# The row norm of x: token-major tiles against transposed rows

### Which function is being tuned?

```python
def encoder_layer(x, g_attn, w_in, ...):
    hn = rmsnorm(x, g_attn)          # x * rsqrt(mean(x*x, -1) + EPS) * g
    proj = hn @ w_in                 # (1024, 1024) @ (1024, 1952)
    qa, ka, va, c_q, c_kv, k_rope = jnp.split(proj, splits, axis=-1)
    qa = rope(qa.reshape(b, s, N_HEADS_A, HEAD_DIM_A))
    ka = rope(ka.reshape(b, s, N_HEADS_A, HEAD_DIM_A))
    o_a = dilated_attention(qa, ka, va).reshape(b, s, WIDTH_A)
    ...                              # o_b: latent attention from c_q, c_kv, k_rope
    x = x + jnp.concatenate([rmsnorm(o_a, g_out_a), rmsnorm(o_b, g_out_b)], axis=-1) @ w_o
    u = depthwise_conv(rmsnorm(x, g_ffn) @ w_up, w_conv, b_conv)
    gate, val = u[..., :D_FF], u[..., D_FF:]
    return x + (jax.nn.silu(gate) * val) @ w_down

def trunk(x):                        # one layer, then the final norm;
    ...                              # run for x_prompt and for x_sample
```

### What does the change do?

The token-major read of x for the norm is taken out, with `x_squares`, `x_rms` and the tiles `xt`. ScalarE squares each transposed tile `xs` right after splitting it (`sq`, two buffers); GpSimd adds the squares of the eight tiles of a half into `acc`; `spread(h)` is now one product of a matrix of ones with half of `acc`, which gives the sum of squares of every token on every partition. ScalarE takes the root of it (`srow`), VectorE the reciprocal and multiplies it into the tables. For v and c, `token_squares` makes the same sums with tokens on partitions, by eight products with a column of ones after `qk_unit(1, 1)`; `token_rms` and `x_rrms` follow from that. A ring slot `xs` comes free when `at_lo` and the square have both been taken from it.

```diff
+        acc = place("acc", [P, S], F32, R_Q + 24)
+        sq = [place(f"sq{i}", [P, H], F32, R_Q + 28 + 2 * i) for i in range(2)]
+        srow = place("srow", [P, S], F32, R_Q + 40)
...
                 free(sp, s_alo, g - 5)
+                free(sp, s_xsq, g - 5)
                 h, k = n // NK, n % NK
                 sp.dma_start(xs[g % 6][:], x_t[k * P:(k + 1) * P, s * S + h * H:s * S + h * H + H]).then_inc(s_xs[g % 6], 16)
-
-            def load_xt(s, t):
-                if s == 0:
-                    free(sp, s_xss, t - 1)
-                    i = t % 2
-                else:
-                    sp.wait_ge(s_xss, 8 * s + t)
-                    i = 1
-                sp.dma_start(xt[i][:], x_v[s * NT + t]).then_inc(s_xt[i], 16)
...
-            load_xt(0, 0)
-            load_xt(0, 1)
...
-                    if s + 1 < N_SEQ and c < NT:
-                        load_xt(s + 1, c) if c else sp.dma_start(xt[1][:], x_v[(s + 1) * NT]).then_inc(s_xt[1], 16)
...
                 def spread(h):
-                    pe.wait_ge(s_xrs, s + 1)
-                    for t in range(4 * h, 4 * h + 4):
-                        mm = pe.matmul(pair[3][:, t * P:(t + 1) * P], xrs[:, t:t + 1].to_broadcast([P, P]), idn[:],
-                                       start=True, stop=True)
+                    pe.wait_ge(s_acc, 16 * s + 8 * h + 8)
+                    pe.matmul(pair[3][:, half(h)], one[:, 0:1].to_broadcast([P, P]), acc[:, half(h)],
+                              start=True, stop=True).then_inc(s_bc, 1)
+
+                def token_squares():
+                    pe.wait_ge(s_row, 2 * s + 2)
+                    for t in range(NT):
+                        mm = pe.matmul(pair[3][:, t:t + 1], acc[:, t * P:(t + 1) * P], one[:, 0:1], start=True, stop=True)
                     mm.then_inc(s_bc, 1)
...
                 qk_unit(0, 0)
                 qk_unit(0, 1)
-                if s == 0:
-                    pe.wait_ge(s_idn, 16)
                 free(pe, s_ya, s * NCH * NT)
                 spread(0)
                 qk_unit(1, 0)
                 spread(1)
                 qk_unit(1, 1)
+                token_squares()
+                if s == 0:
+                    pe.wait_ge(s_idn, 16)
...
                 act.activation(at_hi[k][:, half(h)], xs[g % 6][:], ACT.Identity, scale=gat[:, k:k + 1]).then_inc(s_ahi, 1)
-
-            def x_squares(s, t, junk_buf):
-                i = t % 2 if s == 0 else 1
-                act.wait_ge(s_xt[i], 16 * (t // 2 + 1) if s == 0 else 64 + 16 * (t + 1))
-                if t:
-                    act.wait_ge(s_xss, NT * s + t)
-                act.activation(junk_buf[:], xt[i][:], ACT.Square, accum_out=xss[:, t:t + 1]).then_inc(s_xss, 1)
-
-            def x_rms(s):
-                act.wait_ge(s_xss, NT * (s + 1))
-                act.activation(xsd[:], xss[:], ACT.Sqrt, bias=eps[:, 0:1], scale=1.0 / D).then_inc(s_xsd, 1)
+                free(act, s_acc, g - 1)
+                act.activation(sq[n % 2][:], xs[g % 6][:], ACT.Square).then_inc(s_xsq, 1)
+
+            def row_rms(s, h):
+                act.wait_ge(s_bc, 3 * s + h + 1)
+                act.activation(srow[:, half(h)], pair[3][:, half(h)], ACT.Sqrt, bias=eps[:, 0:1], scale=1.0 / D).then_inc(s_row, 1)
+
+            def token_rms(s):
+                act.wait_ge(s_bc, 3 * s + 3)
+                act.activation(xsd[:], pair[3][:, 0:NT], ACT.Sqrt, bias=eps[:, 0:1], scale=1.0 / D).then_inc(s_xsd, 1)
...
-                        x_squares(0, t, junk)
-                    x_rms(0)
                 else:
                     act.wait_ge(s_dn, s * NCH * NT)
                     for n in range(4, 16):
                         x_hi(s, n)
-                for j in range(2, 6):
+                w_hi_split(s, 2)
+                row_rms(s, 0)
+                w_hi_split(s, 3)
+                row_rms(s, 1)
+                token_rms(s)
+                for j in range(4, 6):
...
-                        x_squares(s + 1, c, junk3)
...
-                    x_rms(s + 1)
...
-                    dve.wait_ge(s_bc, 2 * s + h + 1)
+                    dve.wait_ge(s_row, 2 * s + h + 1)
                     dve.wait_ge(s_tabl, 32 * (s + 1))
+                    dve.reciprocal(srow[:, half(h)], srow[:, half(h)]).then_inc(s_rrow, 1)
+                    dve.wait_ge(s_rrow, 2 * s + h + 1)
                     for tab in (cost, sint):
-                        op = dve.tensor_tensor(tab[:, half(h)], tab[:, half(h)], pair[3][:, half(h)], ALU.mult)
+                        op = dve.tensor_tensor(tab[:, half(h)], tab[:, half(h)], srow[:, half(h)], ALU.mult)
                     op.then_inc(s_tabs, 1)
...
-                    x_rrms()
...
                 rope(1)
+                x_rrms()
                 rope(2)
                 w_lo_split(s, 4)
...
-                    dve.wait_ge(s_xsd, s + 2)
-                    dve.reciprocal(xrs[:], xsd[:]).then_inc(s_xrs, 1)
...
+                if s > 0:
+                    pool.wait_ge(s_hs, 16 * s)
+                for n in range(16):
+                    h = n // NK
+                    pool.wait_ge(s_xsq, 16 * s + n + 1)
+                    if n % NK == 0:
+                        pool.tensor_copy(acc[:, half(h)], sq[n % 2][:]).then_inc(s_acc, 1)
+                    else:
+                        pool.wait_ge(s_acc, 16 * s + n)
+                        pool.tensor_tensor(acc[:, half(h)], acc[:, half(h)], sq[n % 2][:], ALU.add).then_inc(s_acc, 1)
...
```

More of the change, by code:

```diff
@@ L73, in encoder_kernel @@
         gat = small("gat", [P, NK], 3552)
-        xss, xsd, xrs = (small(n, [P, NT], 212480 + 32 * i) for i, n in enumerate(("xss", "xsd", "xrs")))
+        xsd, xrs = small("xsd", [P, NT], 212480), small("xrs", [P, NT], 212512)
+        one = small("one", [P, 1], 212544)
         at_hi = [place(f"at_hi{k}", [P, S], F32R, R_X + 8 * k) for k in range(NK)]
@@ L79, in encoder_kernel @@
         xs = [place(f"xs{i}", [P, H], F32, R_REST + 2 * i) for i in range(6)]
-        xt = [place(f"xt{i}", [P, D], F32, R_O + 24 + 4 * i) for i in range(2)]
+        acc = place("acc", [P, S], F32, R_Q + 24)
+        sq = [place(f"sq{i}", [P, H], F32, R_Q + 28 + 2 * i) for i in range(2)]
+        srow = place("srow", [P, S], F32, R_Q + 40)
         w_hi = [place(f"w_hi{i}", [P, NK, P], F32R, R_Q + 8 * i) for i in range(2)]
@@ L174, in encoder_kernel @@
         s_xs = [sem(f"x_rows_landed{i}") for i in range(6)]
-        s_xt = [sem(f"x_tile_landed{i}") for i in range(2)]
         s_ahi, s_alo = sem("x_rows_hi"), sem("x_rows_lo")
-        s_xss, s_xsd, s_xrs, s_bc, s_tabl, s_tabs = sem("x_squares"), sem("x_rms"), sem("x_rrms"), sem("rrms_spread"), sem("rotary_tables_landed"), sem("rotary_tables_scaled")
+        s_xsq, s_acc, s_row, s_rrow = sem("x_squared"), sem("x_squares_added"), sem("row_rms"), sem("row_rrms")
+        s_xsd, s_xrs, s_bc, s_tabl, s_tabs = sem("x_rms"), sem("x_rrms"), sem("squares_summed_by_row"), sem("rotary_tables_landed"), sem("rotary_tables_scaled")
         s_ws = [sem(f"w_tile_landed{i}") for i in range(2)]
@@ L334, in _ @@
                     load_xs(s, n)
-                    if s == 0 and n in (9, 11, 13, 15):
-                        load_xt(0, (n - 5) // 2)
                     if s == 0 and n == 11:
@@ L341, in _ @@
                 if s == 0:
-                    for t in range(6, NT):
-                        load_xt(0, t)
                     sp.dma_start(stk[:], stack_ident).then_inc(s_const, 16)
@@ L1059, in x_lo @@
                                          ALU.mult, ALU.subtract).then_inc(s_alo, 1)
+            dve.memset(one[:], 1.0)
             dve.memset(eps[:], EPS).then_inc(s_eps, 1)
```

### Where does the old version spend its time?

One profiled execution on the slowest core, in us unless ns is written; L12 is line 12 of the kernel. 1 busy time (PEld: TensorE's weight loads), 2 busy tenths in 40 slices (PEclk: granted clock), 3 DMA queues, 4 the chain that ended last, 5 costly groups with the idle time before them and its releaser, 6 DMA issues. The chain is left out here.

```text
span 3035.9 us, 39278 instructions
## 1 busy us (share of the span) xinstructions
PE 2919.5 (96%) x16272; PEld 2553.0 (84%) x16272; DVE 1760.2 (58%) x2521; ACT 1206.9 (40%) x1970; POOL 236.6 (8%) x140
## 2 busy tenths in 40 slices
PE   7969999999999999999999699999999999999998
PEld 6969988989888888888779699899898888888887
DVE  4339967775544544444463499687745454444445
ACT  3127756663422222222221378576624221222222
POOL 0023202200000000000000322122000000000000
PEclk9989999999999999999999899999999999999999
DMA  6222122112012211112151221221121111111111
GB/s 222 74 66 56 33 93 58 55 36 77 28 56 63 70 49 49 56 49 71 48 176 53 70 56 29 96 58 52 36 70 35 49 56 49 42 49 49 49 49 56
DMA packets 159585, 188.96 MB, mean 62 GB/s; under 512 B 20720, under 2 KB 119920, under 8 KB 158896
## 3 DMA queue, kind: packets, MB, share of 16 engines
q1 hardware_dynamic: 159408, 186.44, 20.1%
HBM read 158.88 MB, written 27.26 MB: 61 GB/s over the span
## 5 line engine op out<-in xcount | busy, mean ns | idle before, releaser
L462 PE MATMUL pair<-at_hi,wu_hi 128*128 128x512 f32 x1408 | 549.5, 390 | 5.2 <-DVE at_lo L1048 5.2
L462 PE MATMUL pair<-at_lo,wu_hi 128*128 128x512 f32 x1408 | 549.2, 390 | 0.0
L462 PE MATMUL pair<-at_hi,wu_lo 128*128 128x512 f32 x1408 | 548.8, 390 | 0.0
L1048 DVE TENSOR_TENSOR pt_lo<-pair,pt_hi 128x512 fp32r<-128x512 f32 x512 | 330.0, 686 | 100.6 <-ACT pt_hi L880 100.5
L880 ACT CAST pt_hi<-pair 128x512 fp32r<-128x512 f32 x512 | 275.7, 590 | 166.5 <-PE pair L598 158.9
L1361 DVE TENSOR_TENSOR x<-pair,x 128x1024 f32<-128x1024 f32 x176 | 215.1, 1223 | 180.9 <-PE pair L462 180.2
L462 PEld LDWEIGHTS pair<-at_hi,wu_hi 128*128 128x128 f32 x1408 | 265.0, 188 | 60.7 <-DVE at_lo L1048 5.7
L462 PEld LDWEIGHTS pair<-at_hi,wu_lo 128*128 128x128 f32 x1408 | 265.2, 188 | 55.3
L462 PEld LDWEIGHTS pair<-at_lo,wu_hi 128*128 128x128 f32 x1408 | 265.1, 188 | 54.9
L865 ACT ACTIVATE prob<-pair,nm 128x1024 f32<-128x1024 f32 x256 | 289.4, 1130 | 27.9 <-DVE nm L1190 27.7
L462 PE MATMUL pair<-wd_hi,h_hi 128*128 128x512 f32 x704 | 275.2, 391 | 8.1 <-DVE x L1361 8.1
(11 more groups left out here) (177 smaller groups left out, 5447.2 us busy)
## 6 DMA issues: line engine op xcount, KB each, us to landing
ust<-in_w_up SPq DMA_DIRECT2D x88, 512.0 KB, 3.8
ust<-in_w_down SPq DMA_DIRECT2D x44, 512.0 KB, 4.3
wst<-in_w_qk SPq DMA_DIRECT2D x16, 512.0 KB, 4.7
xs<-in_x_t SPq DMA_DIRECT2D x32, 256.0 KB, 6.6
xt<-in_x_seqs SPq DMA_DIRECT2D x16, 512.0 KB, 3.9
o<-q_rows SPq DMA_DIRECT2D x32, 256.0 KB, 4.1
o<-k_rows SPq DMA_DIRECT2D x32, 256.0 KB, 4.7
x<-in_x_seqs SPq DMA_DIRECT2D x16, 512.0 KB, 4.7
```

The costliest lines, as they stand in the source:

```text
L462: mm = pe.matmul(dst, lhs, rhs, start=(i == 0), stop=(i == n - 1))
L1048: return dve.tensor_tensor(out_, full, hi.bitcast(F32), ALU.subtract)
```

### How long did it take before?

| what | before |
| --- | --- |
| time, median of 3 runs | 3035.39 us (3032.01 to 3037.48) |
| profiled execution, its own time | 3037.73 us |
| span of its profile | 3035.9 us |
| TensorE (PE) busy | 2919.5 us, 96% |
| VectorE (DVE) busy | 1760.2 us, 58% |
| ScalarE (ACT) busy | 1206.9 us, 40% |
| GpSimd (POOL) busy | 236.6 us, 8% |
| DMA moved, 0 to 20 us and 20 to 40 us | 292 and 267 GB/s |
| PE busy in 0 to 20 us and in 20 to 40 us | 10.87 and 13.40 us |
| PE waits for `at_lo`, first 100 us | 15.0 us in 5 waits, the longest 8.4 (the start) |
| PE waits for `x` / for `w_lo`, 1495 to 1600 us | 7.4 us (one) / 4.4 us (two, the longest 3.6) |
| one split `at_hi` of 128x512 on ScalarE, alone | 0.72 us |
| one subtraction of 128x1024 on GpSimd | 2.39 us |

### What was expected?

TensorE, 96% busy, was taken as the bound. First sequence -10 (start) and +10.6 (wait, half clock), second +3.6 (wait) and +3.4 (head): about 7 us slower, so 3042 us, range 3033 to 3050.

### What happened to the run time?

New time over old: 1.0069, so slower.

The changed kernel takes 3056.11 us (median, 3053.76 to 3057.52) against 3034.89 us before (the runs of the table above and one more): a ratio of 1.0069, with a 95% interval of 1.0052 to 1.0087. It is slower, by about 21 us, or 0.7%. The profiled execution took 3053.76 us, with a span of 3052.0 us. It is the shortest of its four, and the profiled one before, with 3037.73 us, was longer than every timed run of that kernel: what is read from these two traces adds up to 16.1 us of loss, not 21.

A forecast was written before the change was run, and what follows sets the result against it.

The forecast's parts named there:

- The gain at the start: First sequence: without token-major x, TensorE runs through and starts its second tile pair at about 36, not 46.1: 10 us gained.
- The new wait in the first sequence: After TensorE's unit (1,1), x_rrms before rope(2) and token_rms before w_hi 4 make TensorE resume 7.2 us later.
- half clock: First sequence, behind the new wait: TensorE runs at about half clock, costing 3.4 us.
- What the order is worth by itself: x_rrms before rope(2), token_rms before w_hi 4: 7.2 + 3.4 us lost in the first sequence, 3.6 in the second.
- The same wait in the second sequence: Before w_lo 4 in the second sequence: 3.6 us more, since 3.6 us were already lost there.
- The step that failed: Head of the second sequence: squares shift the at_lo chain about 2.5 us, 0.9 comes before the last down-products; 3.4 us.

### Why the prediction had the direction right and the size wrong

The forecast was slower by 7 us, to 3042 us, with a range up to 3050 and a chance of 0.5 for slower; its four terms, -10, +10.6, +3.6 and +3.4, add up to 7.6. Measured were 3056.11 us, 21 us more than before. Three of the terms came out near what was forecast, for the reason given; the fourth left out what cost most.

The main cause of the measured loss is that GpSimd's additions and VectorE's splits get in each other's way. VectorE's split of an x tile (its low part, 128x512) takes 1.75 us beside an addition and 0.75 without, its final norm (128x1024) 2.12 and 1.28. At the head of the second sequence VectorE does both in turn, and TensorE only just trails it: this head became 15.1 us longer. With nothing but such additions put into the kernel before, on scratch tiles for which no critical work waits, the kernel lost 13.7 us, and that head became 14.3 us longer. With the additions of the changed kernel cut to one column, it came to 3040.56 us, 4.0 above the kernel before timed beside it, and that head was 2.5 us longer than before.

How they get in each other's way shows where they meet only once: in the kernel with nothing but the additions put in, an addition and a split that started together took 1.26 and 1.85 us, and the split ended 0.55 us after the addition. It took 1.10 us longer than the 0.75 it takes otherwise, most of the length of the addition. Both instructions of VectorE read two tiles from SBUF, the on-chip memory, and so does the addition. The Trainium skill ("SBUF — State Buffer", section "Who interferes with whom") says that a VectorE instruction with two SBUF inputs contends with a GpSimd instruction that reads SBUF, and that the port pair which the two share is an exclusive lock. The trace agrees: the pair took 1.85 us, near the 1.26 + 0.75 of one after the other. What the engines hold meanwhile no trace here shows directly, and no run put the tiles at other addresses.

Point by point:

- The gain at the start was forecast as 10 us, because the first sequence starves for x while 4 MB of token-major x go by. That mechanism was right: the waits of TensorE for x fell from 15.0 us to the first one of 8.5, and the low part of weight tile 2 was ready at 37.95 us in place of 46.1. The term was 8.1 us. Of the rest, 1.2 us are again the additions: they put the splits 1.59 us apart (15 in 23.87 us) where some 1.3 had been counted on, and with them cut to one column ScalarE came to weight tile 2 at 34.48 us in place of 35.64. The other 0.7 us stay open.
- The new wait in the first sequence, where the reciprocal of the token sums stands ahead of a rotation and of the low part of weight tile 4, was forecast as 7.2 us (its four parts add up to 7.3), with 3.4 us of half clock behind it. The wait was right: that low part was ready at 66.68 + 1.2 = 67.9, and TensorE went on 7.25 us after the end of its unit, of which 5.4 were the wait behind the token products. It was granted 0.50 of its clock from 68 to 72 us. Gain and loss together were forecast as 0.6 us lost, and 1.3 were; with 8.1 gained and 7.25 waited, that leaves some 2.1 us for the clock, an estimate, in place of 3.4.
- What the order is worth by itself was priced too high. With the root and the reciprocal of the token sums put behind the work on weight tiles 4 and 5, the kernel took 3049.74 us, 6.4 us under the changed kernel, or 8.0 when each is set against the kernel before timed beside it: not 10.6 in the first sequence and 3.6 in the second. A part of the lateness is not the order's: a wait of 1.7 us for the same weight tile stays, the clock still falls behind it (0.59 from 64 to 68 us), and the token products remain.
- The same wait in the second sequence was forecast as 3.6 us more than before. From weight tile 2 to tile 6 it was 3.5 us, and TensorE went on 7.25 us after the end of its unit there too, as forecast.
- The step that failed is the head of the second sequence, forecast as 3.4 us longer and measured as 15.1. It said: "with squares between, the at_lo chain, which TensorE only just trailed, shifts about 2.5 us, and 0.9 comes before the last down-products." It counted what the squares add to ScalarE's queue, and it had no term for GpSimd's additions beside VectorE: it put an addition at half of the 2.39 us of 1024 columns, and what the two engines cost each other at nothing, without a reason. For what it did count, the size was about right: with the additions cut to one column this head was 2.5 us longer than before. The missing term is the other 12.6. Taking most squares out, with the additions in place, changed the median by 0.8 us, within the spread. The split chain went from 17.8 us (1529.35 to 1547.14) to 28.7 (1533.43 to 1562.09), 10.9 us longer, and TensorE's waits for the splits from 0.6 to 8.6 us. Its wait before the last down-products grew by 3.4 us, to 10.8, because three splits in front of VectorE's addition took 5.09 us in place of 2.07. That makes 11.4 of the 15.1 us; the other 3.7 were not split further. They hold the stretches at lower clock: 0.50 up to 1516 us, some 5 us after TensorE had gone on at 1510.72, where it had been some 4 us before the change, and 0.67 from 1556 to 1560.

### What carries over to other kernels?

When work moves to an idle engine, don't price only that engine and the queue that feeds it: look at what the other engines do in the same stretch, and whether their instructions take longer beside the new ones. GpSimd was busy 8% of the span, but here it was given the stretch where VectorE paced TensorE. A cheap test is to add the work alone, on scratch, to the old kernel, and to read the durations of its neighbours.

### What did the runs show that was not expected?

The slowing goes by instruction. At the head of the second sequence, where VectorE's split took 1.75 us beside the additions, VectorE's small reciprocal with one input kept its 0.15 us, and ScalarE's split of 128x512 its 0.71. GpSimd is slowed as well: an addition of 128x512 took 1.26 us beside a single split, which then took 1.85, and 13.76 / 7 = 1.97 us on average in the second half of the second sequence, where VectorE has one such instruction after the other. In the first sequence the same slowing cost only some 1.2 us: the splits came 1.59 us apart there, against the 1.37 us that TensorE needs for a tile.

A reciprocal of 128x512 on VectorE took 3.35 us, against 0.20 for 128x8; there are two of them in each sequence. With the token sums' root and reciprocal moved back, VectorE works without a gap from the second of them to the low part of weight tile 4, for which TensorE still waits 1.7 us. So this reciprocal is enough to explain that wait, though no run did without it.
